# A two-block transformer layer at 256 tokens: reordering VectorE's and ScalarE's work at four places beside the matmuls

## The diff under test

At the start both halves of x are loaded by the SP queue, instead of one half of the tokens by each of two queues. ScalarE rounds unit 2 between the two passes that square the tokens, and unit 3 ahead of the copy of the inverse root; VectorE takes unit 2's remainder ahead of the sum of the squares, and copies x ahead of the first reads of the sums; TensorE spreads the inverse root in the middle of unit 2's pair instead of in the middle of unit 1's second half. In the first norm GpSimd makes two low parts instead of five, and VectorE six instead of three; `LATE_BEFORE` counts them. In the last two turns of the first up projection the remainder follows the taps, as in all other turns, and no longer comes first. In the branches of the second block the remainder of step 1 comes behind that step's norm, splits and gating.

```diff
-POOL_LOWS = {0: 5, 2: 3, 4: 5}
-LATE_BEFORE = {0: 0, 2: 3, 4: 8}
+POOL_LOWS = {0: 2, 2: 3, 4: 5}
+LATE_BEFORE = {0: 0, 2: 6, 4: 11}
...
@@ SyncE
             for h in range(2):
-                sp.dma_start(xtok[:, 0, h * 512:(h + 1) * 512], xin[:, 0, h * 512:(h + 1) * 512]).then_inc(x_loaded[h], 16)
+                for i in range(2):
+                    sp.dma_start(xtok[:, i, h * 512:(h + 1) * 512], xin[:, i, h * 512:(h + 1) * 512]).then_inc(x_loaded[h], 16)
...
@@ ScalarE
-            xin = A["x"][0].rearrange("(i p) d -> p i d", p=P)
-            for h in range(2):
-                act.dma_start(xtok[:, 1, h * 512:(h + 1) * 512], xin[:, 1, h * 512:(h + 1) * 512]).then_inc(x_loaded[h], 16)
             act.wait_ge(consts, CONSTS)
...
             square_tokens(0)
+            round_unit(2)
             square_tokens(1)
             act.wait_ge(stat_done, 1)
             act.activation(rms[:, :], msq[:, 0, :], ACT.Sqrt, bias=eps[:, :], scale=1.0 / D).then_inc(root_done, 1)
-            round_unit(2)
+            round_unit(3)
             copy_inv(0)
-            round_unit(3)
...
@@ VectorE
+            rest_unit(2)
             dve.wait_ge(sq_done, 2)
             dve.tensor_tensor(msq[:, 0, :], msq[:, 0, :], msq[:, 1, :], ALU.add).then_inc(stat_done, 1)
             norm_inverse(0)
-            rest_unit(2)
+            for e in range(4):
+                copy_x(e)
             dve.wait_ge(mm_done, 1)
             dve.wait_ge(inv_copied, 1)
...
-            for e in range(4):
-                copy_x(e)
             rest_unit(3)
...
@@ VectorE, ffn_up
                 def one(r, i=0):
 
-                    rest_first = with_conv and r >= n_hidden - 2
-                    if rest_first:
-                        rest_unit(U[name] + r + 3, i)
                     add_halves(r, i)
...
-                    if not rest_first:
-                        rest_unit(U[name] + r + 3, i)
+                    rest_unit(U[name] + r + 3, i)
...
@@ VectorE, branches of the second block
             for e in range(4):
-                if e:
+                if e > 1:
                     rest_unit(U["BA"] + e + 2)
...
+                if e == 1:
+                    rest_unit(U["BA"] + e + 2)
...
@@ TensorE
-            spread_inv(0)
             half_pair(1, 1, (2,), **raw_parts).then_inc(mm_done, 1)
-            pair(2, parts=unscaled(0))
+            pair(2, parts=unscaled(0), between=lambda: spread_inv(0))
```

## The computation

```python
def first_block(x, ...):
    xn = _rmsnorm(x, mix_norm[l])
    lru_x, lru_gate, q, k, v, qi, ki, wi, gate_a, gate_b = _split_cols(xn @ w_in[l])
    ya = (_rg_lru(_causal_dwconv(lru_x, ...), ...) * gelu(lru_gate)) @ w_lru_br[l]
    yb = _dsa_attention(qh, kh, vh, qih, ki, wih, rel_bias) @ w_attn_br[l]   # top 64 keys of each query
    x = x + (sigmoid(gate_a) * ya + sigmoid(gate_b) * yb) @ w_out[l]
    up = _rmsnorm(x, ffn_norm[l]) @ w_up[l]                                  # 1024 -> 2 x 3072
    g_ffn = _causal_dwconv(up[..., :D_FF], ffn_conv_w[l], ffn_conv_b[l])     # 3 taps over the tokens
    x = x + (gelu(g_ffn) * up[..., D_FF:]) @ w_down[l]
    return x + sigmoid(_rmsnorm(x, ple_norm[l]) @ w_ple_gate[l]) * (p[l] @ w_ple_proj[l])

def second_block(x, ...):
    x = x + 0.5 * swiglu_ffn(rms_norm(x, ffn1_norm), ffn1_w_in, ffn1_w_out)  # 2 x 2816
    # y_a: chunked band attention, y_b: differential attention, both of rms_norm(x, mix_norm) @ w_mix_in
    x = x + (g_a * (y_a @ w_branch_a) + g_b * (y_b @ w_branch_b)) @ w_o
    x = x + 0.5 * swiglu_ffn(rms_norm(x, ffn2_norm), ffn2_w_in, ffn2_w_out)
    return rms_norm(x, final_norm)
```

## Baseline

| | before |
|---|---|
| time, median of 3 runs (lowest to highest) | 1052.11 us (1051.79 to 1053.94) |
| the profiled execution's own time | 1051.96 us |
| its span | 1050.2 us |
| granted TensorE clock, mean | 0.998 |
| PE busy | 1037.2 us (99%) |
| VectorE (DVE) busy | 776.7 us (74%) |
| ScalarE (ACT) busy | 588.9 us (56%) |
| GpSimd (POOL) busy | 183.8 us (18%) |
| DMA, mean | 178 GB/s |

### One profiled run, no edit

The page is one execution under the profiler, slowest core; times in us unless marked ns, Lnnn a source line. Parts: engine busy times, 40 slices in busy tenths (PEclk is TensorE's granted clock), DMA queues, the critical chain, the costliest instruction groups (busy, mean ns, idle before and its releaser), DMA issues.

```text
span 1050.2 us, 18083 instructions
## 1 busy us (share of the span) xinstructions
PE 1037.2 (99%) x6894; PEld 948.7 (90%) x6894; DVE 776.7 (74%) x962; ACT 588.9 (56%) x831; POOL 183.8 (18%) x209
## 2 busy tenths in 40 slices
PE   8999999999999999999999999999999999999998
PEld 7899999899888887899888888999989998888887
DVE  5799875768999996558887866575686688878653
ACT  5665799445656555457545444446576455454442
POOL 0400001222311211012222221010000222222210
PEclk9999999999999999999999999999999999999999
DMA  7745366755766666466776576664434557765761
GB/s 232 243 148 159 121 203 198 241 161 162 198 172 188 187 178 196 120 204 195 204 199 185 140 215 181 201 200 160 160 122 161 161 161 201 197 180 143 218 183 41
DMA packets 289762, 186.94 MB, mean 178 GB/s; under 512 B 6719, under 2 KB 286342, under 8 KB 289702
## 3 DMA queue, kind: packets, MB, share of 16 engines
q1 hardware_dynamic: 289006, 184.97, 59.9%
q10 hardware_dynamic: 696, 1.14, 0.3%
HBM read 184.94 MB, written 1.08 MB: 177 GB/s over the span
## 4 chain that ended last, share of the span: by engine, by line
PE 83%; DVE 10%; ACT 3%; issue 3%; DVEq 0%; DMA 0%; ACTq 0%; POOL 0%; POOLq 0%
PE psum L1886 19%; PE psum L1922 18%; PE psum L2391 10%; PE psum L1891 10%; PE psum L2394 5%; DVE wl L1260 5%; PE psum L2443 3%; PE psum L1861 2%; PE psum L1863 2%; PE psum L1862 2%; DVE logit L1693 2%; PE psum L2446 1%; DVE page_x L1664 1%; ACT logit L979 1%; DVE page_x L1676 1%
## 5 line engine op out<-in xcount | busy, mean ns | idle before, releaser
L1260 DVE TENSOR_TENSOR wl<-raw,wh 128x2048 fp32r<-128x2048 f32 (+3 forms) x210 | 414.0, 1988 | 95.1 <-ACT wh L591 94.8
L591 ACT ACTIVATE wh<-raw 128x2048 fp32r<-128x2048 f32 (+3 forms) x211 | 329.9, 1582 | 26.2 <-PE psum L1863 11.9
L1886 PE MATMUL psum<-parts,wh 128*128 128x512 f32 x1226 | 294.1, 391 | 0.0
L1886 PEld LDWEIGHTS psum<-parts,wh 128*128 128x128 f32 x1226 | 224.9, 188 | 43.8 <-DVE wl L1260 0.5
L1922 PE MATMUL psum<-parts,wh 128*128 128x256 f32 x1120 | 203.3, 285 | 1.9 <-issue 1.1
L1922 PEld LDWEIGHTS psum<-parts,wh 128*128 128x128 f32 x1120 | 173.9, 192 | 3.6 <-issue 2.1
L1891 PEld LDWEIGHTS psum<-parts,wl 128*128 128x128 f32 x1226 | 158.0, 191 | 6.5
L1891 PE MATMUL psum<-parts,wl 128*128 128x256 f32 x1226 | 160.0, 283 | 0.0
L1922 PE MATMUL psum<-parts,wl 128*128 128x256 f32 x560 | 156.0, 283 | 0.0
L2391 PE MATMUL psum<-parts,wh 128*128 128x512 f32 x476 | 121.0, 394 | 2.6 <-POOL parts L1200 2.6
L957 ACT ACTIVATE page_q<-psum 128x512 f32<-128x512 f32 x68 | 40.4, 594 | 125.2 <-PE psum L1891 125.0
(11 more groups left out here) (267 smaller groups left out, 1223.5 us busy)
## 6 DMA issues: line engine op xcount, KB each, us to landing
raw<-in_ffn_w_in SPq DMA_DIRECT2D x88, 512.0 KB
raw<-in_w_up SPq DMA_DIRECT2D x48, 512.0 KB
raw<-in_w_in SPq DMA_DIRECT2D x23, 1024.0 KB
raw<-in_w_mix_in SPq DMA_DIRECT2D x20, 1024.0 KB
raw<-in_ffn_w_out SPq DMA_DIRECT2D x32, 448.0 KB
raw<-in_w_down SPq DMA_DIRECT2D x24, 512.0 KB
raw<-in_ffn_w_out SPq DMA_DIRECT2D x16, 512.0 KB
raw<-in_w_attn_br SPq DMA_DIRECT2D x4, 1024.0 KB
```

What stands on the lines that cost most here:

```text
L591: act.activation(place(wh, u), place(raw, u), ACT.Copy).then_inc(rounded, 1)
L1260: dve.tensor_tensor(place(wl, u), place(raw, u), place(wh, u).bitcast(F32), ALU.subtract).then_inc(rest, 1)
L1886: mm(banks[base + s], wh[:, u % RING, w:w + P], both[:, t0 + k, :, :].rearrange("p h t -> p (h t)"), start=(k == 0), stop=False)
```

## Timing with the edit

New time over old: 0.9949, so faster.

The kernel after takes 1046.80 us (1046.58 to 1047.23, five runs) against 1051.79 us (1050.87 to 1053.94) for the kernel before, measured beside it: a ratio of 0.9949, 95% interval 0.9938 to 0.9960.

What follows compares the result with a forecast made beforehand. With the matmul engine busy 99% of the span, only its waits count: 0.8 + 0.2 + 0.8 + 1.7 + 0.5 = 4.0 us, taken as 3.5 us, giving 1048.6 us, between 1047.1 and 1050.4 us.

Steps and rivals of the forecast that it cites:

- Start: First projections: unit 2's remainder ahead of the root removes a 0.8 us wait; x by one queue adds 0.2 us.
- The 0.2 us for the queue: Start of the kernel: token rows loaded by one queue bring the first half sooner, counted as 0.2 us.
- First norm: First norm: two low parts on GpSimd end the lows about 4 us sooner, winning 0.8 of 1.1 us idle.
- End of the first up projection: Last turns, taps first: last product about 1.8 us sooner, 2.6 us of down projection waits shrink by about 1.7 us.
- Branches: Branches: the 0.5 us wait behind the last low part goes, as the norm no longer follows a remainder.
- The 0.5 us held back for attention: Attention: VectorE work there may meet part of the early gains, so 3.5 us was taken instead of 4.0 us.
- The way to a slower kernel: Norm and branches: three more VectorE lows delay unit 5's remainder and top-k, output weights load later; 1054.5 us, slower 0.04.

## Afterwards

### Why the prediction was right in direction and too small

**Main cause.** The kernel got 5.0 us faster (1051.79 to 1046.80 us) because TensorE, busy for 99% of the span, lost three of its waits and half of a fourth, and with the fourth a stretch at half clock. The end of the first up projection is half of it: with only its old order put back (remainder ahead of the add in the last two turns) the kernel took 1049.29 us, 2.5 us more. Followed by one and the same matmul in both traces, the span lost 5.2 us: 1.0 at the start, 1.15 in the first norm, 2.2 at the end of the first up projection and 0.8 in and behind the branches. The times of single runs are less sure than the traces, as the kernel before moved between 1051.28 and 1052.07 us beside them.

**Start: right in mechanism, the size not settled.** It was forecast that rounding unit 2 and taking its remainder ahead of the root would remove a wait of 0.8 us, and that x by one queue would give 0.2 us more. The wait went and TensorE came 1.0 us sooner to the index scores behind it; with the start undone the wait of 0.80 us came back and the kernel took 1047.99 us, 1.2 us more. But in the profiled execution of that run the scores came only 0.29 us later than in the kernel after, so the agreement of 1.0 us with the forecast is in part luck. The 0.2 us for the queue is not shown: with two queues the first transposes began at 5.51 us in one run and at 6.24 us in another, with one queue at 5.22 to 5.88 us in six.

**First norm: right in size within 0.35 us, wrong in mechanism.** The prediction said that two low parts on GpSimd instead of five would end about 4 us sooner, and counted 0.8 of the 1.1 us wait. The wait went whole and the pair behind it gained 1.15 us. But GpSimd's lows ended only 1.5 us sooner (43.00 against 41.54 us, of which 0.6 us is the earlier start). The 8.68 us for five were not five equal parts: two of them took 3.86 and 2.78 us while VectorE was at its norm and at a remainder, the other three 0.74 us each. The two that are left took 4.86 and 3.00 us, again beside VectorE's norm and a remainder. The Trainium skill, page "SBUF — State Buffer", section "Who interferes with whom", says that a VectorE instruction with two SBUF inputs contends with a GpSimd instruction that reads SBUF, and that the ports they share are an exclusive lock; this case's trace agrees (0.74 us became 4.86 us). What the 1.1 us consisted of is shown by the trace: nine semaphore instructions of TensorE, about 0.11 us each, run one after another behind GpSimd's last low (from 43.03 us to the weight load at 44.05 us). In the kernel after, GpSimd's last low is waited for by the seventh of the nine, so that six are done by the time it comes, and two are left behind it. With five lows on GpSimd again and the sixteen waits kept, GpSimd ended only 0.33 us later than in the kernel after (41.87 us), but the pair began 1.0 us late. With five lows and three waits in their place, it began at 41.91 us without a wait, and the kernel took 1046.93 us, the same as the kernel after within the noise. That run does not separate all of the 1.0 us, as GpSimd also ended 0.6 us sooner in it.

**End of the first up projection: the step that failed.** The prediction said that the last product would come 1.8 us sooner and TensorE's 2.6 us of waits shrink by 1.7 us. Against the 2.1 us by which this stretch was entered sooner anyway, the product gained 0.9 us. The sum left the remainders at their old length; the last two had taken 1.2 us each. Moved behind the taps, they began together with GpSimd's subtraction and took 1.80 us each, as the one ahead of them did before and after. The prediction left out the clock. Before, TensorE stood for 1.4 and 1.3 us close behind each other, and the granted clock fell to half for 3.4 us; eight matmuls took 1.91 us there and 1.11 us in the kernel after. This gave 1.3 us. So the stretch gave 2.2 us, not 1.7, out of one term that was too large and one that was missing; that the two errors nearly cancel is luck. That it is the standing that lets the clock fall was shown with the old order and ten unused matmuls put into each wait: the clock stayed whole and the kernel took 1048.48 us instead of 1049.29 us. By these times the clock alone is worth about 0.8 us; the rest of the 1.3 us is a wait for the next weights' remainder that the half clock had hidden, and that the new order does not have. The Trainium skill, page "TensorE: Matmul & The Clock Gate", section "What's actually happening", says that the gate sets the clock by how busy the array has been of late; these two runs, with the clock whole and at half, agree.

**Branches: right, 0.3 us too small.** The forecast took the 0.5 us of the waits' row. From start to start of the same matmul the trace shows 0.65 us, and 0.1 us behind it. With the branches alone undone the kernel took 1047.65 us, 0.85 us more.

**The 0.5 us held back for attention: wrong.** It was forecast that VectorE's work in attention would meet a part of the early gains. The lead of 2.14 us at 42 us was still 2.1 us at the first matmul of the down projection (386.89 against 384.77 us). Where a part of a delay was met, it was not in attention: with five lows on GpSimd, 1.0 us of delay became 0.4 us at the end of the first up projection, as there GpSimd and not VectorE stood still the first time that a subtraction and a remainder met. With these 0.5 us, 0.5 us at the end of the up projection, 0.35 us in the norm and 0.3 us in the branches, the 5.2 us of the spans are 1.7 us more than the 3.5 us forecast.

**The way to a slower kernel did not occur.** It was named as three more lows on VectorE and a later load in the branches, and its 1054.5 us was not added up from rows. Three more lows on VectorE cost 1.0 us there (2.08 against 1.08 us), yet unit 5's remainder began at 38.69 us, and TensorE did not wait for it. The later remainder in the branches brought no wait behind it either.

### What to carry to other kernels

Where one engine is busy nearly all the time, read its short waits one by one from start to start of the same instruction, and look at the granted clock right behind each: here two waits of 2.6 us together cost 1.3 us more than their length. A list of waits that are all true is not free, so wait once for the last value of each semaphore, or put the wait for the signal that comes last at the end of the list. When VectorE's work is moved beside GpSimd's, count both at their shared-operand times (1.8 in place of 1.2 us here), not at those of the old place.

### What the runs showed of the hardware

- A GpSimd subtraction of 128x256 took 0.74 us where nothing held it up, 1.83 us beside a remainder of VectorE that took 1.21 us, and 4.86 us beside VectorE's norm. It began at 33.71 us and ended at 38.58 us, 0.6 us behind the last low part of VectorE (37.97 us), so it found no gap between VectorE's instructions, though these were many. When both began within 0.02 us, either engine went first: GpSimd in the kernel after, VectorE in the run with five lows, at the first and third of three meetings.
- A semaphore instruction on TensorE whose condition already held took about 0.11 us from start to start, nine in a row 1.0 us.
- With two waits of 1.4 and 1.3 us and one matmul between them, the granted clock fell to half and stayed there for 3.4 us: in the kernel before inside the second wait, with the old order put back 0.3 us behind it; with a single wait of 1.41 us in the same place it stayed whole.
